# A two-layer RWKV and attention trunk on one core: block inverses, paired experts and late norms

## The diff under test

1. *Inverses.* The first products are ordered to write separate banks. `inverses` uses all four 64 x 64 corners: `tiles()` now yields row half `half` and column half `al` apart, so that the four quarters of the array take turns. X is turned by four 128 x 128 transposes (`turn_x`) instead of a second product, and the second product of each level is gone. Between the levels stand the other chunk products and the gates, which came in `chunks` before.
2. *Chunks.* The four chunks no longer wait for each other's rows: transition matrices `MT` and `QT` are made for three chunks first, and only `step` (state to state) stays in sequence. `z_turned(0)` and `z_turned(1)` stand behind the last chunk.
3. *Experts.* 64 slots for each expert instead of 128 for a group; two experts form a pair, one in each column half of the array. Weights are used as loaded, in f32, in one product. A load is one half of gate and up of a pair, or down of a pair: 2.1 MB, 24 a layer, in 7 buffers which take the room of `w_ring`, `whi`, `wlo` and more. Rows of a DMA are 4 KB. The Fori loop becomes straight code over 8 pairs. More than 64 tokens on an expert take the branch.
4. *Routers.* Turns and squares take the raw residual, the first column half while the second is still projected. The norm's factor comes late: on the logits, and per slot behind gate and up. Logits go to four column tiles of 32. Ranks from comparisons replace max and `first_of`. The gates' arithmetic follows the first gather.
5. *Attention.* Keys, queries and values take raw rows with the gain; the factor goes on as q, k and v leave TensorE. 6 warming products stand in place of 22.

```diff
+                return [(2 * m + q, hf, slice(CH * hf, CH * hf + CH), slice(CH * q, CH * q + CH))
+                        for m in range(4) for hf in range(2) for q in range(2)]
...
-                    for par in range(2):
-                        pe.wait_ge(rw["x_out"], 10 * a + 2 * (l - 1) + par + 1)
-                        for n, hf, half in tiles():
-                            mm = nc.tensor.matmul(at_block(par, half, n), NT_[par][half, n, :], X[par][half, n, :],
-                                                  start=True, stop=True)
...
-                        if l < LEVELS - 1:
-                            for n, hf, half in tiles():
-                                mm = nc.tensor.matmul(at_block(2 + par, half, n), XT[par][half, n, :],
-                                                      W_[par][half, n, :], start=True, stop=True)
-                            mm.then_inc(rw["p_psum"], 1)
-                        for n, hf, half in tiles():
-                            mm = nc.tensor.matmul(at_block(4 + par, half, n), W_[par][half, n, :],
-                                                  XT[par][half, n, :], start=True, stop=True)
+            def lower(par, l, a):
+                for n, hf, half, al in tiles():
+                    mm = nc.tensor.matmul(PS[al, 2 * par + hf, n // 2 * CH:(n // 2 + 1) * CH], NT_[par][half, n, :],
+                                          X[par][half, n, :], start=True, stop=True)
...
+            def turn_x(par):
+                for m in range(4):
+                    mm = nc.tensor.transpose(PS[:, 4 + par, m * P:(m + 1) * P],
+                                             X[par][:, 2 * m:2 * m + 2, :].rearrange("p q s -> p (q s)"),
+                                             ident[:, :])
...
+                        for n, hf, half, al in tiles():
+                            xt, w = XT[par][al, 2 * (n // 2) + hf, :], W_[par][al, 4 * hf + n // 2, :]
+                            dst = PS[half, 2 * par + n % 2, n // 2 * CH:(n // 2 + 1) * CH]
...
+                def step(c):
+                    pe.wait_ge(rw["s_out"], 3 * a + c)
+                    pe.wait_ge(rw["s_psum"], 5 * a + 2 * c)
+                    for b, par, o, ch in heads:
+                        mm = nc.tensor.matmul(sums(c, o, b), MT[c][o, b, :], S[c][o, b, :], start=False, stop=b == 3)
+                    mm.then_inc(rw["s_psum"], 1)
```

The experts:

```diff
+    SLOTS = P // 2
+    NP = E // 2
+    LOADS = [("in", 0, 0), ("in", 0, 1)]
+    for p in range(1, NP):
+        LOADS += [("in", p, 0), ("in", p, 1), ("down", p - 1, 0)]
+    LOADS.append(("down", NP - 1, 0))
+    BUFS = 7
...
-                        m = three(PS[:, 4, :], xe_hi[:, b, :], xe_lo[:, b, :], wh[:, i, :], wl[:, i, :],
-                                  b == 0, b == NC - 1)
...
+                        for c in range(2):
+                            m = nc.tensor.matmul(PS[rows(c), 4, :].rearrange("p (a f) -> p a f", a=2),
+                                                 xe[:, b, rows(c)], w[c][:, i, :, :],
+                                                 start=b == 0, stop=b == NC - 1)
...
+                            for c in range(2):
+                                m = nc.tensor.matmul(PS[rows(c), a, :], hs[:, f, rows(c)], w[c][:, f, a, :],
+                                                     start=f == 0, stop=f == NF - 1)
...
+                for p in range(NP):
+                    more = p < NP - 1
+                    gate_up(p, 0)
...
+                    gate_up(p, 1)
+                    if p:
+                        down(p - 1)
+                    if more:
+                        gather_gates(p + 1)
+                    if p:
+                        turn(p)
+                    if more:
+                        turn_rows(p + 1)
...
+                    if p >= 2:
+                        combine_rows(p - 2, 0)
+                    if p + 2 < NP:
+                        gather(k, p + 2)
+                    if p >= 2:
+                        combine_rows(p - 2, 1, 6 if more else 2)
+                    if p + 2 < NP:
+                        turn_pick(p + 2)
```

Router, attention head and loads:

```diff
+                for b in range(NC):
...
+                    m = nc.tensor.matmul(PS[o, 0, 0:T], wr[k][:, b, :], xT[:, b, :], start=b < 4, stop=b >= 4)
...
+                nc.vector.tensor_tensor(r_cmp[:, :, :, 0:EG], other, own, ALU.is_ge)
+                link(nc.vector.tensor_tensor(r_cmp[:, :, :, EG:2 * EG], other, own, ALU.is_gt))
...
+                turned_halves(nm)
+                stay_warm(6, 0)
...
+                    else:
+                        sp.wait_ge(load_used, k * NL + i - BUFS + 1)
```

More of the change, by code:

```diff
@@ L314, in trunk_program, with __init__ @@
         class Norm:
-            def __init__(s, h_ready, gains, turned=True):
+            def __init__(s, h_ready, gains, turned=True, halves=1, rows=True):
                 s.h_ready = h_ready
@@ L809, in rwkv_phase @@
+                for r in range(HI):
+                    next_dense(k, r)
             def rwkv_phase():
@@ new lines, in moe_phase, with among, gate_weights @@
+                steps[0] = linked
+                with dve.Else():
+                    all_experts(k)
+            def among(out, j, bound):
+                return nc.vector.scalar_tensor_tensor(
+                    out=out.rearrange("p (g e) -> p g e", g=G), in0=rank[:, j, G:NR].rearrange("p (g e) -> p g e", g=G),
+                    scalar=bound, in1=r_fg[:, j, :].unsqueeze(2).broadcast_to([P, G, EG]), op0=ALU.is_lt, op1=ALU.mult)
+            def gate_weights(k):
+                s = moe_sems
@@ L1353, in rwkv_phase @@
+                for a in range(2):
+                    residual(f"moe{k}", (k + 1) * NL, (a,), signal=load_used)
+                for r in range(LO):
+                    next_dense(k, r)
             def rwkv_phase():
@@ new lines, in chunks @@
+                from_keys(0)
+                from_keys(1)
+                pe.wait_ge(rw["xf_out"], 4 * a + 2)
+                for par in range(2):
+                    for n, hf, half, al in tiles():
+                        j, b = n // 4, n % 4
+                        c = (HH * a + 2 * b + par) * HD
+                        mm = nc.tensor.matmul(natural(2 * par, n, half), XT[par][half, n, :],
+                                              kk[half, j, c:c + HD], start=True, stop=True)
+                    mm.then_inc(rw["xf_psum"], 1)
@@ new lines, in chunks @@
+                for par in range(2):
+                    pe.wait_ge(rw["u_out"], 4 * a + par + 1)
+                    for n, hf, half, al in tiles():
+                        mm = nc.tensor.matmul(natural(1 + 2 * par, n, half), XT[par][half, n, :],
+                                              CY[par][half, n, :], start=True, stop=True)
+                    mm.then_inc(rw["u_psum"], 1)
+                pe.wait_ge(rw["xf_out"], 4 * a + 4)
+                for b, par, o, ch in heads:
+                    for c, bank in ((1, 7), (2, 6)):
+                        j, t = rows(c)
+                        mm = nc.tensor.matmul(PS[o, bank, b * HD:(b + 1) * HD], X[par][t, 4 * j + b, :],
+                                              a_s[t, j, ch:ch + HD], start=True, stop=True)
@@ new lines, in chunks @@
+                mm.then_inc(rw["c_psum"], 1)
+                pe.wait_ge(rw["masked"], 4 * a + 4)
+                for c in (1, 2, 3):
+                    j, t = rows(c)
+                    for b, par, o, ch in heads:
+                        q = c // 2 * (c % 2) * 4 + b
+                        mm = nc.tensor.matmul(PS[o, 2 * (c % 2), q * CH:(q + 1) * CH], X[par][t, 4 * j + b, :],
+                                              ArbT[par][t, 4 * j + b, :], start=True, stop=True)
+                mm.then_inc(rw["c_psum"], 1)
@@ L2077, in attn_phase @@
                     keys(0, g)
+                pe.wait_ge(*nm.at("scaled", NT))
+                for j in range(NT):
+                    m = nc.tensor.matmul(PS[:, 4, j * P:(j + 1) * P], ones[:, :], rstd_diag[:, j, :], start=True,
+                                         stop=True)
+                m.then_inc(s["row_psum"], 1)
                 for g in range(2):
@@ L2289, in group @@
-                def group(g):
-                    for i in range(EG):
-                        e, n0 = g * EG + i, nb - 1 + 3 * i
-                        first = isinstance(g, int) and i == 0
-                        gate_up(g, n0 + first, 0)
-                        gate_up(g, n0 + 1 + first, 1)
-                        if not first:
-                            down(g, n0 + 2, e, isinstance(g, int) and i == 1, False)
-                        turn(e)
-                group(0)
-                with pe.Fori(1, G) as g:
-                    group(g)
@@ L2302, in all_experts @@
-                down(0, nb + 3 * E - 1, E, False, True)
+                            for c in range(2):
+                                for f in range(NF):
```

(6 more changed lines are left out.)

1578 lines of the change are left out of this document (843 added, 735 removed).

## The program it belongs to

```python
# RWKV-7, per head: S is 64 x 64
S = S * w_t[:, :, None, :] + sa[..., None] * b_t[:, :, None, :] + v_t[..., None] * k_t[:, :, None, :]
y = jnp.einsum('bhij,bhj->bhi', S, r_t)
...
# experts: D_MODEL 1024, N_EXPERTS 16, D_EXPERT 256
gval, gidx = lax.top_k(pg, 1)
ival, iidx = lax.top_k(pi, TOP_K_INNER)
weight = gval * ival / jnp.sum(ival, axis=-1, keepdims=True)
h = (jax.nn.silu(jnp.einsum('btd,edf->btef', x, w_gate))
     * jnp.einsum('btd,edf->btef', x, w_up))
h = h * gates.astype(h.dtype)[..., None]
return jnp.einsum('btef,efd->btd', h, w_down)
```

## Where the time went without the edit

| | |
|---|---|
| median of 3 runs | 865.92 us (863.87 to 871.66) |
| profiled execution | 864.62 us |
| its span (first to last instruction) | 862.8 us |
| mean granted TensorE clock | 0.945 |
| TensorE, VectorE, ScalarE, GpSimd busy | 91%, 66%, 50%, 11% of the span |
| DMA, mean over the span | 168 GB/s, 145.23 MB |

### Profiler output for the unedited kernel

One profiled execution on the slowest core, in us unless ns is written; L12 is line 12 of the kernel. 1 busy time (PEld: TensorE's weight loads), 2 busy tenths in 40 slices (PEclk: granted clock), 3 DMA queues, 4 the chain that ended last, 5 costly groups with the idle time before them and its releaser, 6 DMA issues.

```text
span 862.8 us, 16374 instructions
## 1 busy us (share of the span) xinstructions
PE 785.0 (91%) x6857; PEld 652.6 (76%) x6857; DVE 570.1 (66%) x647; ACT 428.6 (50%) x445; POOL 91.9 (11%) x108
## 2 busy tenths in 40 slices
PE   1899898999899888999999979999898999999995
PEld 1667578976799778787878758997576978787873
DVE  4858976211454964678898974477636377989895
ACT  3445534410343352567676763566525166767663
POOL 9700443000211100000000000011200000000000
PEclk9999999965799998999999998999989799999998
DMA  9923431000000280689898972543217078989881
GB/s 247 308 72 122 146 136 44 5 2 1 2 5 3 103 264 1 209 299 324 291 320 280 327 242 59 186 147 104 93 48 245 2 239 298 324 280 323 289 294 51
DMA packets 97738, 145.23 MB, mean 168 GB/s; under 512 B 4744, under 2 KB 70448, under 8 KB 97664
## 3 DMA queue, kind: packets, MB, share of 16 engines
q1 hardware_dynamic: 96848, 142.28, 49.0%
q0 software_dynamic: 816, 1.90, 1.0%
HBM read 143.11 MB, written 1.05 MB: 167 GB/s over the span
## 4 chain that ended last, share of the span: by engine, by line
PE 76%; DVE 15%; ACT 4%; issue 3%; DMA 1%; DVEq 0%; ACTq 0%; SPq 0%
PE ps L1733 15%; PE ps L1735 14%; PE ps L1734 14%; DVE w_lo L1078 4%; PE ps L2152 3%; PE ps L1717 3%; PE ps L1895 2%; PE ps L1913 2%; DVE w_lo L1218 2%; PE ps L1909 2%; PE ps L1776 2%; PE ps L2059 1%; PE ps L2200 1%; PE ps L1970 1%; PE ps L1967 1%
## 5 line engine op out<-in xcount | busy, mean ns | idle before, releaser
L650 ACT ACTIVATE w_hi<-w_ring 128x2048 fp32r<-128x2048 f32 x80 | 153.1, 1915 | 109.0 <-PE ps L1735 100.3
L1078 DVE TENSOR_TENSOR w_lo<-w_ring,w_hi 128x2048 fp32r<-128x2048 f32 x80 | 184.5, 2317 | 32.2 <-PE ps L1735 30.7
L1218 DVE TENSOR_TENSOR w_lo<-w_ring,w_hi 128x2048 fp32r<-128x2048 f32 x48 | 109.1, 2286 | 6.1 <-PE ps L1735 5.8
L708 ACT ACTIVATE w_hi<-w_ring 128x2048 fp32r<-128x2048 f32 x48 | 92.0, 1916 | 37.4 <-PE ps L1735 37.4
L1733 PE MATMUL ps<-w_hi,xe_hi 128*128 128x512 f32 x256 | 102.7, 401 | 6.1 <-DVE xe_lo L1236 3.2
L1735 PE MATMUL ps<-w_hi,xe_lo 128*128 128x512 f32 x256 | 100.6, 393 | 0.0
L1734 PE MATMUL ps<-w_lo,xe_hi 128*128 128x512 f32 x256 | 100.6, 393 | 0.0
L1733 PE MATMUL ps<-w_hi,xa_hi 128*128 128x512 f32 x128 | 53.1, 415 | 13.3 <-DVE xa_lo L1390 8.8
L1733 PEld LDWEIGHTS ps<-w_hi,xe_hi 128*128 128x128 f32 x256 | 48.5, 189 | 17.8 <-DVE xe_lo L1236 3.4
L1733 PE MATMUL ps<-w_hi,hs_hi 128*128 128x512 f32 x128 | 52.9, 413 | 7.0 <-DVE hs_lo L1250 4.0
L1735 PEld LDWEIGHTS ps<-w_hi,xe_lo 128*128 128x128 f32 x256 | 48.5, 189 | 10.5
(11 more groups left out here) (342 smaller groups left out, 1597.2 us busy)
## 6 DMA issues: line engine op xcount, KB each, us to landing
w_ring<-in_moe_w_gate_dram SPq DMA_DIRECT2D x64, 512.0 KB, 3.9
w_ring<-in_moe_w_up_dram SPq DMA_DIRECT2D x64, 512.0 KB, 4.9
w_ring<-in_moe_w_down_dram SPq DMA_DIRECT2D x64, 512.0 KB, 4.7
w_ring<-in_rw_w_rkv_dram SPq DMA_DIRECT2D x24, 512.0 KB, 5.7
w_ring<-in_w_kv_dram SPq DMA_DIRECT2D x16, 512.0 KB, 5.1
w_ring<-in_rw_w_out_dram SPq DMA_DIRECT2D x8, 512.0 KB, 6.3
w_ring<-in_sb_w_q_dram SPq DMA_DIRECT2D x8, 512.0 KB, 4.8
w_ring<-in_sb_w_out_dram SPq DMA_DIRECT2D x8, 512.0 KB, 4.3
```

The source lines that it names most:

```text
L650: nc.scalar.activation(whi[n % HI][:, :, :], w_ring[n % RING][:, :, :], ACT.Copy).then_inc(hi_ready, 1)
L708: nc.scalar.activation(whi[n % HI][:, :, :], w_ring[slot][:, :, :], ACT.Copy).then_inc(hi_ready, 1)
L1078: nc.vector.tensor_tensor(wlo[n % LO][:, :, :], w_ring[n % RING][:, :, :], whi[n % HI][:, :, :].bitcast(f32), ALU.subtract).then_inc(lo_re ...
L1218: nc.vector.tensor_tensor(wlo[n % LO][:, :, :], w_ring[n % RING][:, :, :], whi[n % HI][:, :, :].bitcast(f32), ALU.subtract).then_inc(lo_re ...
```

## Forecast, written ahead of the run

TensorE's work bounds the experts, with DMA close behind; handovers bound the routers; both bound the recurrence. Savings 71 + 32 + 9 + 48 = 160 took 864.6 to 704.6, plus 1.3 for the median: 706 us, own range 688 to 730.

## On the chip

The edit saved 18.6% of the run time.

The changed kernel takes 705.32 us (median of 4 runs, 702.97 to 706.22) beside 864.89 for the kernel before (median of 4, 861.55 to 871.66): a ratio of 0.814, 95% interval 0.809 to 0.820. The forecast was 706. The profiled execution took 704.5 us in its span. Single times of the kernel before spread from 846 to 881 us in later runs, with mean granted clocks from 0.97 down to 0.92, those of the changed kernel from 703 to 707. Between the shortest executions of both, 845.8 and 702.6, the change is worth 143 us and not 160.

A forecast was written before the change was run, and what follows sets the result against it.

The forecast's parts named there:

- Experts, -71: Expert stages of both layers: unsplit f32 weights and paired column halves bring eight pairs to 133 us a layer, saving 71 us.
- Together: Expert products: both column halves run at once, so a double product costs 0.857 us, against 1.71 one after the other.
- Rival 1: Expert column halves: weight loads stand exposed, two to a double product at 0.136 us each, adding 52: 758 us; chance 0.07.
- Rival 4: Expert column halves exclude each other and each pass waits for its load: 2.26 us a double product, 975 us; chance 0.02.
- no margin at that rate: Expert weight loads: at 343 GB/s the last load lands 120 us after the first product, just when TensorE reaches it.
- nothing is queued before them: Experts: with weight splits gone, ScalarE's and VectorE's parts, some 6 us each in 16, have no queued work ahead and hide.
- Routers, -32: Both routers: last projection to first expert product takes 14.7 us, saving 14.8 + 17.6 = 32 us.
- Attention head, -9: Last residual add to first key product: about 3 us instead of 12, saving 9 us.
- Recurrence, -48: Inverses and chunks of both halves save 55 us; turning z gives back 6 to 7, net 48.
- About 4.7: Each inverse level: four groups at 0.48, transposes, one `products` and copy waits take about 4.7 us instead of 6.5.
- First chunks, -28.5: First half's chunk part: 44 us before, with four gates and half clock, becomes 15.5 at full clock, saving 28.5.
- rival 3: Small parts stay slow: both chunk parts at half clock (2 x 10.5), routers 5 us longer each: 737 us; chance 0.12.

## Review

### Why the prediction was right, point by point

- *What bounds it.* Held: in the expert stages after, the chain is TensorE's.
- *Experts, -71; measured -74.* "Together", taken from the attention output in the earlier trace rows, held: a double product is 0.857 to 0.877 us. It holds because the loops take turns at every product, a condition that the prediction does not name. Rival 1 needed an exposed load of 0.136 us in each pass, a start distance of 0.56 us; it is 0.43 to 0.44. The rule that the Trainium skill gives in "TensorE: Matmul & The Clock Gate" (Part 3, Packing small matmuls), a load overlaps only when the row group differs, isn't borne out for column halves here: the loads of 0.137 us lie beside products. The same part also lets a load go ahead into a background weight buffer, which rival 1 leaves out; no run here shows which of the two hides it. Rival 4 decided from 1.69 us a double product; even the run with all eight of one half in a row stays at 15.8 / 12 = 1.31.
- *DMA hidden; it was.* But "rows of 4 KB, which I count at nothing" was a term of the sum: they make 410 GB/s of 367, worth 4 us by the medians and 6.5 by the profile. And "no margin at that rate" was too careful in one way, since pairs 1.7 us shorter still did not wait, and blind in another: the price falls on the loads of the next stage, whose split stands in ScalarE's program ahead of the last pair's `silu`. The prediction's "nothing is queued before them", said of ScalarE's and VectorE's parts, fails there.
- *Routers, -32; measured -36.* 13.0 us where 14.7 was counted.
- *Attention head, -9; measured -8.4.* The stage behind it gained another 2.2, uncounted.
- *Recurrence, -48; measured -38.* This step was mis-sized. "About 4.7" a level fits a level in which nothing else happens, and left out what stands beside. The levels of the first inverse in TensorE's timeline:

```profile
150.30 0.69 PE L2013 MATMUL ps<-inv,n_t 64*64 64x64 f32 x32 [0.25 <-ACT inv L1024]
150.93 0.66 PE L2020 MATMUL ps<-ident,inv 128*128 128x128 f32 x4
151.64 0.69 PE L2013 MATMUL ps<-inv,n_t 64*64 64x64 f32 x32
152.26 0.66 PE L2020 MATMUL ps<-ident,inv 128*128 128x128 f32 x4
152.85 1.16 PE L2006 MATMUL ps<-RT,KT 64*64 64x64 f32 x64
153.83 0.63 PE L2064 MATMUL ps<-w_lev,inv_t 64*64 64x64 f32 x28
154.99 0.82 PE L2064 MATMUL ps<-w_lev,inv_t 64*64 64x64 f32 x36 [0.52 <-issue]
156.02 0.69 PE L2013 MATMUL ps<-inv,n_t 64*64 64x64 f32 x32 [0.21 <-ACT inv L1024]
...
160.78 0.56 PE L2013 MATMUL ps<-inv,n_t 64*64 64x64 f32 x18 [0.25 <-ACT inv L1024]
...
168.00 0.69 PE L2013 MATMUL ps<-inv,n_t 64*64 64x64 f32 x32 [0.22 <-ACT inv L1024]
```

Level 2 takes 156.02 - 150.30 = 5.7 us, level 3 takes 4.8 and level 4 takes 7.2: 17.7, where three times 4.7 is 14.1. Within a level `lower` needs 0.63 and not 0.48 us for 16 products and four transposes 0.6 to 0.7 and not 0.44, which the sum's room for waits took up. Of the 3.6 us too many, `values` in level 4, on two corners, is 2.3; no term of the sum has it. Another 1.2 (0.5 in level 2, 0.6 in level 4) goes to "issue", in which the engine waited for nothing that the profile shows. The clock's lower level (1.2 GHz) at 131 to 137 us costs 1.1 us in the transposes, which completes the 4.7 that the first inverse missed, and makes up most of the +2.4 ahead of it. The second inverse missed 2.2 for the same `values` and "issue". Second chunks and projection together missed 1.7: there the clock fell again, at 254 to 260 us, behind the gap of 4.16 us in which VectorE ends the second half's norm.
- *First chunks, -28.5; measured -29.0.* The nearness hides the parts: by the run with idle products some 17 us are clock, 8.4 gates that moved into the inverses, and 3 to 4 the chunks. An execution of the kernel before whose clock holds would have had 17 us less to give.
- *The clock (rival 3).* Neither chunk part ran at half clock. That was right, but "I have no row of this mixture" looked at the wrong thing: the kernel before ran its own mixture at full clock when idle products filled the gap ahead. That the changed kernel's clock held in the chunks was not worked out from anything, and is luck in part.
- *Sum.* 160 forecast, 158 measured: the recurrence's 10 us too much and the 8 to 9 us that experts, routers and attention gave above their terms nearly cancel. The closeness of 706 to 705.3 is partly luck.

### What to carry to other kernels

Two products on half the array each cost one when they lie in different column halves (or corners) and follow each other closely in the queue; write the loops so that the halves take turns at every instruction. Read the price of such a mode from any place where the kernel already uses it. When a stage shows half the granted clock, look at what TensorE did just before it before blaming the stage's own mixture: in two places here idle products in the gap ahead kept the clock up. Look also at what the next stage's first loads hold up: an engine that works in order and waits for them early stops the stage that still runs.

### What the runs showed of the hardware beyond what was expected

- Products of a free column half start ahead of their turn, by about three records: the 12 double products of a pair cost 12.3 us in stretches of 8 records, 15.8 in stretches of 16 and 8, and 10.5 in alternation.
- 1 KB rows for two thirds of the bytes took DMA from 409 to 367 GB/s at full share.
- One gap of 1.3 us and 32 small products behind it, in the kernel before, were followed by 42 us at half clock in the profiled execution. In all ten profiles of the changed kernel and its variants with the gap of 4.2 us, the clock fell behind it, for 2 to 6 us; in the two with idle products in the gap it did not.
- The clock fell for 3 to 7 us around 131 us, at the end of 32 products of 128x2 (4.1 us), in nine of the twelve profiles of the changed kernel and its variants; no run shows why.
